# Half weight tiles between the last input slices, the first norm's sums inside the third tile, result banks renumbered, and a new order at the end of attention

## The chip, the core and the metric

The kernel runs on one core of a Trainium2 chip. The metric is the device time of one execution in microseconds. The core has a tensor engine (PE), a vector engine (DVE), an activation engine (ACT), GpSimd (POOL) and a queue engine (SP) that issues most of the loads. Each engine runs its own instructions in the order written, and engines wait for each other by semaphores alone.

## The reference, cut to what matters

One layer for 512 prompt frames and 32 sample frames, which go through every product together as 544 columns:

```python
xn = rms_norm(x, g_mix)
u, q, k, v, gate_a, gate_b = split(xn @ w_in)
A = pool_mixer(u) ; B = stick_breaking_attention(q, k, v)   # 8 heads of 64
x += (sigmoid(gate_a) * (A @ w_pool_up) + sigmoid(gate_b) * (B @ w_sb_up)) @ w_out
x += square(relu(rms_norm(x, g_mlp) @ w_up)) @ w_down
x += sigmoid(rms_norm(x, g_ple) @ w_ple_gate) * (p @ w_ple_proj)
y  = rms_norm(x, g_final)
```

The attention has no softmax. A weight is `exp(log_sigmoid(z) + suffix)`, where `suffix` is the sum of `log_sigmoid(-z)` over the later keys. The sample frames attend over 256 cached keys and their own 32.

## The kernel before

**Numbers and tiles.** Every dense product is made of three: each factor is split into a high and a low part, and high times high, high times low and low times high are summed in PSUM. ACT writes the high part of a weight tile (`w_hi`, 128 x 1024) from the loaded `raw`, DVE the low part (`w_lo`); `split` does this for one tile. A weight tile gives one result of 128 x 544: 8 steps over k, 6 matmuls of 272 columns each (lines 1052, 1055, 1058). `raw` has two places, so SP's load of a tile waits until the split of the tile two before it is done; `w_hi` and `w_lo` have four places.

**Result slots.** PSUM's 8 banks are four slots of two. `result_slot(n)` says in which slot the n-th result lies, and `take(n)` (or `place_for`) makes PE wait until the result before it in that slot has been read (`taken`). The scores of the prompt lie in banks 4 to 6, the sum of weighted values in bank 7, the scores and outputs of the sample frames in banks 4, 5 and 6.

**The start.** SP issues half a tile of weights, inputs 0 and 1, the other half, inputs 2 to 4, the whole of weight tile 1, inputs 5 to 7. ACT makes `a_hi` of each input as it lands (`input_hi`), DVE `a_lo` (`input_lo`); tile 1 is split after input 4. PE follows in tile 0, one k step for each input. Then ACT squares the inputs into two buffers, and DVE adds the squares (`add_square`, first a copy, then seven additions), with the split of tile 2 after the fifth. After tile 1 PE sums the squares over partitions (`stats`); DVE and ACT make `rn` of that, 1 over the root. The results of tiles 0 to 3 are q, k, v and u of head pair 0. DVE multiplies q and k by `rn` first, then cuts q and k into parts, splits tiles 4 and 5, and then comes to v and u. PE's scores wait for v's pass, since v's slot lies under them.

**The end of attention.** After head pair 3 PE does, in order: `pool_part(0)`, the suffix sums of the last head (`sums`), `pool_part` 1 to 3, the last head's `outputs`, the sample frames' scores, a transpose of their values (`N_VS`), `pool_part` 4 and 5, the sample frames' suffix sums, `pool_part(6)`, their outputs, `pool_part(7)`. A `pool_part` is half a tile, four k steps; two of them share a weight tile. `gated` on DVE reads each result. Then come eight half tiles `N_ATT` (the attention's projection), whose results DVE and ACT turn into the operand `b_hi`, `b_lo` of `w_out`, and the results `N_OUT` of `w_out`, each added to x. The first two of these go step by step with `b_lo`. The `up` products follow.

Of the kernel before, what the change touches and what calls it, by code (L numbers as in the profile page):

```python
# [12 lines left out]
P = 128  # L13
# [162 lines left out]
def result_slot(n):  # L176

    return n if n < 3 else n % 4 if n >= N_ATT else n % 2
# [53 lines left out]
def hybrid_step_kernel(nc, w_tiles, x_t, p_t, ck_t, cv, state_t, w_grp, vecs,  # L232
                       y_t, k_t, v_t, pool_t):
    ctx = ExitStack()
    with ctx:
# [157 lines left out]
        half_in = [sem("half_in0"), sem("half_in1")]  # L393
# [107 lines left out]
        def _(sp):  # L501

            first = (("w", 0), ("x", 0), ("x", 1), ("w", 1), ("x", 2), ("x", 3), ("x", 4), ("w", 2), ("x", 5),
                     ("x", 6), ("x", 7))
            for what, n in first:
                if what == "x":
                    sp.dma_start(xt[:, n, :], x_t[n, :, :]).then_inc(x_in[n], 16)
                elif n < 2:
                    part = slice(n * D_MODEL // 2, (n + 1) * D_MODEL // 2)
                    sp.dma_start(raw[:, 0, part], w_tiles[0, :, part]).then_inc(half_in[n], 16)  # L510
                else:
                    sp.dma_start(raw[:, 1, :], w_tiles[1, :, :]).then_inc(raw_in[1], 16)
# [160 lines left out]
        def _(act):  # L673
# [47 lines left out]
            def half(n, done):  # L721
                part = slice(n * D_MODEL // 2, (n + 1) * D_MODEL // 2)
                act.wait_ge(half_in[n], 16)
                act.activation(w_hi[:, 0, :, :].rearrange("p k c -> p (k c)")[:, part], raw[:, 0, part],
                               ACT.Copy).then_inc(done, 1)
# [4 lines left out]
            for k in range(KT):  # L730
# [139 lines left out]
            act.activation(work_s2, work_s2, ACT.Ln, bias=1.0).then_inc(ln_done, 1)  # L870
            split(T_MIX + 3 + AHEAD)
# [158 lines left out]
        def _(pe):  # L1030
# [12 lines left out]
            def dense(base, s, ks, acts, ready=None, weights_ready=None, opens=True, closes=True, at=cols):  # L1043

                for q, (k, wk) in enumerate(ks):
# [11 lines left out]
                    for h in range(2):  # L1057
                        mm = pe.matmul(base[:, h, :], w_lo[:, s, wk, :],  # L1058
                                       at(hi, k, h * HALF, (h + 1) * HALF),
                                       start=False, stop=(closes and q == len(ks) - 1), skip_group_check=True)  # L1060
                return mm
# [84 lines left out]
            def pool_part(m):  # L1146
# [6 lines left out]
                      at=lambda part, g, lo, hi: mean_part(part, g)[:, lo:hi]).then_inc(full, 1)  # L1153

            def pair(i):
                first = isinstance(i, int) and i == 0
                last = isinstance(i, int) and i == PAIRS - 1
                if first:

                    dense(result(0), 0, ALL, A, lambda k: (xlo_done, k + 1),  # L1160
                          lambda k: (half_lo_done, 1) if k < KT // 2 else (wlo_done, 1)).then_inc(full, 1)
                else:
                    tile(0, i)
                tile(1, i)
                if first:
                    pe.wait_ge(const_made, N_CONST)
                    pe.wait_ge(sq_added, KT)
                    stats(None).then_inc(stat0, 1)
                else:
                    sums(1, i - 1)  # L1170
                tile(2, i)
                if first:
                    tile(3, i)
# [36 lines left out]
            pair(PAIRS - 1)  # L1210
            pool_part(0)
# [8 lines left out]
            pe.wait_ge(past_in, 32)  # L1220
            for b in range(2):
                for p in range(PAIRS):
                    pe.matmul(zs_ps[:, b * ZS + p * 2 * DEC:b * ZS + (p + 1) * 2 * DEC],
                              ckt[:, p, P * b:P * (b + 1)], qbd[:, p, :],
                              start=(b == 0 and p == 0), stop=False, skip_group_check=True)
            for p in range(PAIRS):
                mm = pe.matmul(zs2_ps[:, p * 2 * DEC:(p + 1) * 2 * DEC], kst[:, p, :], qbd[:, p, :],
                               start=(p == 0), stop=False, skip_group_check=True)
            mm.then_inc(z_done, 1)
            take(N_VS)  # L1230
            for p in range(PAIRS):
                mm = pe.transpose(psum[0:DEC, 2 * result_slot(N_VS), P * p:P * (p + 1)], vst[:, p, :], ident[:, :])
            mm.then_inc(full, 1)

            pool_part(4)
            pool_part(5)
            pe.wait_ge(spm_done, HEADS * QB + 1)
            tri, one = negtri[:, :].bitcast(F32), negone[:, :].bitcast(F32)
            for b in range(2):
                z = zs_ps[:, b * ZS:(b + 1) * ZS]  # L1240
                pe.matmul(z, tri, work[:, b * ZS:(b + 1) * ZS], start=False, stop=False, skip_group_check=True)
                if b == 0:
                    pe.matmul(z, one, work[:, ZS:2 * ZS], start=False, stop=False, skip_group_check=True)
# [702 lines left out]
```

## Time and profile before

| | us |
|---|---|
| median of 3 runs | 801.84 (801.75 to 803.47) |
| the profiled execution | 800.91 |
| its span, first to last instruction | 799.2 |
| PE busy | 777.9 (97%) |
| DVE busy | 486.4 (61%) |
| ACT busy | 378.0 (47%) |

The span is what the profile shows of the execution; 1.7 us lie around it. A busy PE means that matmuls are in flight, since they overlap: the next one starts before the one before has ended.

### The profile page before, as it was taken

To read this page: it belongs to the slowest core of one execution; us is meant where nothing else is said; L and a number is where in the kernel's file an instruction comes from. 1 tells how busy PE (TensorE), PEld (TensorE's weight loads), DVE (VectorE), ACT (ScalarE), POOL (GpSimd) and SP (SyncE) were. 2 spreads that over 40 slices of the span, in tenths; PEclk is the share of its full clock that TensorE was granted. 3 is DMA by queue.
4 is the path that set the end of the run, shared out by engine and by line. 5 is a ranking of instruction groups with operands and counts; after the bars stand their busy time and mean duration, and the time that the engine had idled before them with its cause. 6 is when DMAs were issued, how large, how long until landed. Compare 5 with 4: busy or idle time off the path is not lost.

```text
span 799.2 us, 14314 instructions
## 1 busy us (share of the span) xinstructions
PE 777.9 (97%) x6066; PEld 768.4 (96%) x6066; DVE 486.4 (61%) x577; ACT 378.0 (47%) x434; POOL 99.5 (12%) x169
## 2 busy tenths in 40 slices
PE   8999999999999999999999999999999999999994
PEld 8899999999998899999999999999999999999993
DVE  6765556555555637777864357523763357677975
ACT  7544534524575443665642155313642245555643
POOL 1040240250250000010001100010001100100001
PEclk9999999999999999999999999999999999999998
DMA  6333231231231115886474856586484856826502
GB/s 233 120 118 109 77 112 52 82 104 54 86 101 54 54 44 190 242 210 177 142 209 129 200 178 179 160 196 173 159 212 125 188 189 179 206 71 161 128 1 112
DMA packets 32953, 110.18 MB, mean 138 GB/s; under 512 B 4480, under 2 KB 4480, under 8 KB 32896
## 3 DMA queue, kind: packets, MB, share of 16 engines
q1 hardware_dynamic: 24624, 84.72, 32.0%
q0 software_dynamic: 6016, 21.04, 14.5%
q10 hardware_dynamic: 2256, 3.60, 1.2%
q8 instruction: 44, 0.72, 0.4%
q14 instruction: 13, 0.11, 0.0%
HBM read 94.33 MB, written 4.52 MB: 124 GB/s over the span
## 4 chain that ended last, share of the span: by engine, by line
PE 89%; DVE 6%; ACT 2%; issue 1%; DMA 1%; SPq 0%; DVEq 0%
PE psum L1308 24%; PE psum L1052 19%; PE psum L1058 19%; PE psum L1055 19%; PE psum L1104 3%; DMA raw<-w_tiles 1%; PE psum L1033 1%; PE psum L1090 1%; PE psum L1091 1%; DVE work L1428 1%; PE psum L1035 1%; PE psum L1034 1%; DVE w_lo L1404 1%; PE psum L1386 1%; PE psum L1120 1%
## 5 line engine op out<-in xcount | busy, mean ns | idle before, releaser
L693 ACT ACTIVATE w_hi<-raw_more 128x1024 fp32r<-128x1024 f32 x84 | 88.7, 1056 | 135.1 <-PE psum L1058 102.6
L1055 PE MATMUL psum<-b_lo,w_hi 128*128 128x272 f32 x688 | 142.0, 288 | 0.0
L1052 PE MATMUL psum<-b_hi,w_hi 128*128 128x272 f32 x672 | 139.0, 288 | 0.0
L1058 PE MATMUL psum<-b_hi,w_lo 128*128 128x272 f32 x672 | 138.9, 288 | 0.0
L1412 DVE TENSOR_TENSOR w_lo<-raw_more,w_hi 128x1024 fp32r<-128x1024 f32 x84 | 102.3, 1222 | 35.6 <-ACT w_hi L693 35.4
L1052 PE MATMUL psum<-a_hi,w_hi 128*128 128x272 f32 x576 | 120.9, 291 | 2.4 <-DVE a_lo L1418 1.7
L1058 PE MATMUL psum<-a_hi,w_lo 128*128 128x272 f32 x576 | 119.1, 288 | 0.0
L1055 PE MATMUL psum<-a_lo,w_hi 128*128 128x272 f32 x576 | 118.8, 288 | 0.0
L1308 PE MATMUL psum<-u_hi,w_hi 128*128 128x272 f32 x560 | 115.9, 288 | 1.0 <-issue 0.9
L1308 PE MATMUL psum<-u_hi,w_lo 128*128 128x272 f32 x560 | 115.7, 288 | 0.0
L1308 PE MATMUL psum<-u_lo,w_hi 128*128 128x272 f32 x560 | 115.5, 287 | 0.0
L1055 PEld LDWEIGHTS psum<-b_lo,w_hi 128*128 128x128 f32 x688 | 108.1, 188 | 0.0
L1052 PEld LDWEIGHTS psum<-b_hi,w_hi 128*128 128x128 f32 x672 | 105.5, 188 | 0.0
L1058 PEld LDWEIGHTS psum<-b_hi,w_lo 128*128 128x128 f32 x672 | 105.1, 189 | 0.0
L1052 PEld LDWEIGHTS psum<-a_hi,w_hi 128*128 128x128 f32 x576 | 90.3, 188 | 3.6 <-DVE a_lo L1418 2.1
L1055 PEld LDWEIGHTS psum<-a_lo,w_hi 128*128 128x128 f32 x576 | 90.5, 188 | 0.0
L1058 PEld LDWEIGHTS psum<-a_hi,w_lo 128*128 128x128 f32 x576 | 90.0, 189 | 0.0
L1308 PEld LDWEIGHTS psum<-u_hi,w_hi 128*128 128x128 f32 x560 | 87.9, 188 | 1.6 <-issue 1.4
L1308 PEld LDWEIGHTS psum<-u_lo,w_hi 128*128 128x128 f32 x560 | 88.4, 188 | 0.0
L1308 PEld LDWEIGHTS psum<-u_hi,w_lo 128*128 128x128 f32 x560 | 87.4, 188 | 0.0
L1681 DVE TENSOR_TENSOR xt<-psum,xt 128x544 f32<-128x544 f32 x40 | 28.9, 723 | 89.3 <-PE psum L1058 89.3
L1404 DVE TENSOR_TENSOR w_lo<-raw,w_hi 128x1024 fp32r<-128x1024 f32 x42 | 53.1, 1264 | 44.1 <-ACT w_hi L685 43.9
(236 smaller groups left out, 1002.6 us busy)
## 6 DMA issues: line engine op xcount, KB each, us to landing
raw_more<-w_tiles SPq DMA_DIRECT2D x84, 512.0 KB, 4.5
raw<-w_tiles SPq DMA_DIRECT2D x67, 512.0 KB, 3.5
raw_more<-w_tiles POOLq DMA_DIRECT2D x16, 512.0 KB, 7.1
raw_more<-raw_more POOLq DMA_DIRECT2D x14, 512.0 KB, 8.7
xt<-x_t SPq DMA_DIRECT2D x8, 272.0 KB, 4.7
y_t<-xt SPq DMA_DIRECT2D x8, 272.0 KB, 2.6
raw<-w_tiles POOLq DMA_DIRECT2D x4, 512.0 KB, 7.6
raw_more<-raw POOLq DMA_DIRECT2D x3, 512.0 KB, 6.5
```

Of the source, the lines that this page charges most:

```text
L693: act.activation(w_hi[:, t % W_RING, :, :].rearrange("p k c -> p (k c)"), src, ACT.Copy)\
L1033: pe.matmul(out, hi, rhi, start=first, stop=False, skip_group_check=True)
L1034: pe.matmul(out, hi, rlo, start=False, stop=False, skip_group_check=True)
L1035: return pe.matmul(out, lo, rhi, start=False, stop=last, skip_group_check=True)
L1052: pe.matmul(base[:, h, :], w_hi[:, s, wk, :], at(hi, k, h * HALF, (h + 1) * HALF), start=(opens and q == 0), stop=False, skip_group_check= ...
L1055: pe.matmul(base[:, h, :], w_hi[:, s, wk, :], at(lo, k, h * HALF, (h + 1) * HALF), start=False, stop=False, skip_group_check=True)
L1058: mm = pe.matmul(base[:, h, :], w_lo[:, s, wk, :], at(hi, k, h * HALF, (h + 1) * HALF), start=False, stop=(closes and q == len(ks) - 1), s ...
L1104: mm = pe.matmul(z, lhs[:, :], part[:, SOF + Z_OFF[c]:SOF + Z_OFF[c] + Z_LEN[c]], start=False, stop=(c == QB - 1), skip_group_check=True)
L1308: mm = pe.matmul(out[:, two, :], w_part[:, t % W_RING, 2 * k + two, :], u_part[:, op, k, :], start=(OPENS[s] and k == 0 and w_part is w_hi ...
L1404: dve.tensor_tensor(w_lo[:, s, :, :].rearrange("p k c -> p (k c)"), raw[:, t % RAW_RING, :], w_hi[:, s, :, :].rearrange("p k c -> p (k c)" ...
L1412: dve.tensor_tensor(w_lo[:, t % W_RING, :, :].rearrange("p k c -> p (k c)"), src, w_hi[:, t % W_RING, :, :].rearrange("p k c -> p (k c)"), ...
L1681: dve.tensor_tensor(halves(xt[:, m, :]), slot(n), halves(xt[:, m, :]), ALU.add).then_inc(taken, 1)
```

## The change

At the start, tile 1 is loaded and split in halves, as tile 0 was: the first half after input 6, the second after input 7. The first addition of squares takes two squares at once and the copy is gone; tile 2 is split after the fourth square. PE goes from tile 1 straight into tile 2 and takes the `stats` behind its second k step. Result 3 (u) lies in slot 0, and v is multiplied right after k. At the end of attention `pool_part(1)` goes ahead of the last head's suffix sums, the transposes of the sample values ahead of that head's outputs, and the sample frames' suffix sums and outputs go between the k steps of `pool_part` 5 and 7. On ACT the high part of the attention's result is made behind the sample frames' logarithms, and one split moves behind `prob_hi`; on DVE the splits move behind one `gated` and `head_out`, and `heads_lo` behind a `gated`. `N_ATT` and `N_OUT` begin in slot 2 instead of slot 1.

```diff
 def result_slot(n):
-    return n if n < 3 else n % 4 if n >= N_ATT else n % 2
+    return (n if n < 3 else 0) if n < 4 else (n - N_ATT + 2) % 4 if n >= N_ATT else n % 2
...
-            first = (("w", 0), ("x", 0), ("x", 1), ("w", 1), ("x", 2), ("x", 3), ("x", 4), ("w", 2), ("x", 5),
-                     ("x", 6), ("x", 7))
+            first = (("w", 0), ("x", 0), ("x", 1), ("w", 1), ("x", 2), ("x", 3), ("x", 4), ("x", 5), ("x", 6),
+                     ("w", 2), ("x", 7), ("w", 3))
...
                 if k == 1:
                     half(1, whi_done)
-                if k == 4:
-                    split(1)
+                if k == 6:
+                    half(2, half_hi_done)
+            half(3, whi_done)
...
             for k in range(KT):
                 square(k, 0)
-                if k == KT // 2:
+                if k == 3:
                     split(2)
...
             split(T_MIX + AHEAD)
-            split(T_MIX + 1 + AHEAD)
             prob(1, PAIRS - 1)
             prob_hi(1, PAIRS - 1)
+            split(T_MIX + 1 + AHEAD)
             split(T_MIX + 2 + AHEAD)
-
-            act.wait_ge(y_done, HEADS)
-            av = a_hi[:, 0:PAIRS * TOK].rearrange("p (k t) -> p k t", k=PAIRS)
-            act.activation(av[:, :, 0:SEQ], ysb[:, :, 0:SEQ], ACT.Copy).then_inc(ybhi_done, 1)
...
             act.activation(work_s2, work_s2, ACT.Ln, bias=1.0).then_inc(ln_done, 1)
+            act.wait_ge(y_done, HEADS)
+            av = a_hi[:, 0:PAIRS * TOK].rearrange("p (k t) -> p k t", k=PAIRS)
+            act.activation(av[:, :, 0:SEQ], ysb[:, :, 0:SEQ], ACT.Copy).then_inc(ybhi_done, 1)
...
+            def first_stats(q):
+
+                if q == 1:
+                    pe.wait_ge(const_made, N_CONST)
+                    pe.wait_ge(sq_added, KT)
+                    stats(None).then_inc(stat0, 1)
...
+                    dense(result(1), 1, ALL, A, None,
+                          lambda k: (half_lo_done, 2) if k < KT // 2 else (wlo_done, 2)).then_inc(full, 1)
+                    weights(2)
+                    dense(result(2), 2, ALL, A, aside=first_stats).then_inc(full, 1)
+                    tile(3, i)
...
             pool_part(0)
+            pool_part(1)
             sums(1, PAIRS - 1)
-            pool_part(1)
             pool_part(2)
             pool_part(3)
+            new_rows()
             outputs(1, PAIRS - 1)
...
+            past_scores()
             pool_part(4)
-            pool_part(5)
...
+            pool_part(5, past_sums)
             pool_part(6)
...
-            pool_part(7)
+            pool_part(7, past_outputs)
...
                 if k == 0:
-                    dve.tensor_copy(acc, e).then_inc(sq_added, 1)
+                    return
+                if k == 1:
+                    dve.tensor_tensor(acc, ev[:, 1, 0:TOK], ev[:, 2, 0:TOK], ALU.add).then_inc(sq_added, 2)
...
                     normed(1, k, i, S1_PER, pair_result(1, i)).then_inc(taken, 1)
+                    normed(2, v, i, S1_PER, pair_result(2, i)).then_inc(taken, 1)
...
             gated(N_POOL[1], 1, 2)
-            split(T_MIX + 1 + AHEAD)
             prob_lo(1, PAIRS - 1)
             gated(N_POOL[2], 2, 3)
+            split(T_MIX + 1 + AHEAD)
             gated(N_POOL[3], 3, 4)
-            split(T_MIX + 2 + AHEAD)
-            head_out(1, PAIRS - 1)
-            heads_lo(1, slice(0, SEQ))
-
             dve.wait_ge(full, N_VS + 1)
             dve.tensor_copy(vsn, psum[0:DEC, 2 * result_slot(N_VS), :]).then_inc(taken, 1)
+            head_out(1, PAIRS - 1)
+            split(T_MIX + 2 + AHEAD)
...
             gated(N_POOL[4], 4, 5)
+            heads_lo(1, slice(0, SEQ))
             gated(N_POOL[5], 5, 6)
```

`past_scores`, `new_rows`, `past_sums` and `past_outputs` hold the same matmuls as the lines that stood there; `past_scores` has one wait more, for the last head's `prob_done`. `dense` calls `aside(q)` behind its k step q. `past_sums` does its first part behind step 1 of `pool_part(5)` and the rest behind step 2; `past_outputs` does two of its four head pairs behind step 0 of `pool_part(7)` and two behind step 1.

## Rows read from the trace of the kernel before

**Rows 1.** The page, part 1: engine, busy us, share of the span, instructions.

```profile
PE 777.9 (97%) x6066; PEld 768.4 (96%) x6066; DVE 486.4 (61%) x577; ACT 378.0 (47%) x434; POOL 99.5 (12%) x169
```

**Rows 2.** Timeline of PE, 12 to 38 us: start, length, engine, line, form [idle before, releaser].

```profile
12.95 0.52 PE L1052 MATMUL psum<-a_hi,w_hi 128*128 128x272 f32 x2 [1.72 <-DVE a_lo L1418]
...
21.64 1.16 PE L1080 MATMUL psum<-work,negone 128*128 128x272 f32 x4 [0.16 <-DVE work L1428]
...
29.09 0.49 PE L1052 MATMUL psum<-a_hi,w_hi 128*128 128x272 f32 x2 [0.27 <-DVE ev L1452]
...
36.29 0.47 PE L1090 MATMUL psum<-b_hi,b_lo 128*128 128x512 f32 x1 [0.95 <-issue]
...
37.97 0.50 PE L1052 MATMUL psum<-a_hi,w_hi 128*128 128x272 f32 x2
```

**Rows 3.** Timeline of ACT, 9 to 14 us.

```profile
9.88 1.06 ACT L685 ACTIVATE w_hi<-raw 128x1024 fp32r<-128x1024 f32 x1 [0.64 <-DMA raw<-w_tiles]
...
13.04 1.21 ACT L709 ACTIVATE ev<-xt 128x544 f32<-128x544 f32 x2 [0.19 <-issue]
```

**Rows 4.** Timeline of DVE, 14 to 38 us.

```profile
14.20 0.43 DVE L1425 COPY work<-ev 128x544 f32<-128x544 f32 x1
...
19.12 2.38 DVE L1428 TENSOR_TENSOR work<-work,ev 128x544 f32<-128x544 f32 x3
...
35.47 0.72 DVE L1452 TENSOR_TENSOR ev<-psum,rn 128x544 f32<-128x544 f32 x1
...
36.98 0.18 DVE L1577 TENSOR_TENSOR upad<-psum,rn 128x32 f32<-128x32 f32 x1
```

**Rows 5.** Windows: length, busy of PE, PEld, DVE, ACT, POOL, clock, DMA share, GB/s.

```profile
7.00:11.00 4.00, 4.00 (x32) 3.80 (x31) 3.08 (x6) 3.32 (x6) 0.00 (x0) 1.00 1.03 399
...
13.00:15.00 2.00, 2.00 (x16) 2.00 (x17) 1.90 (x4) 1.53 (x3) 0.00 (x0) 1.00 0.97 330
```

**Rows 6.** Timeline of PE, 254 to 292 us.

```profile
254.31 0.50 PE L1104 MATMUL psum<-b_hi,negtri 128*128 128x512 f32 x1 [0.58 <-DVE b_lo L1491]
...
266.61 0.50 PE L1118 MATMUL psum<-b_hi 128*128 128x512 f32 x1 [0.26 <-DVE b_lo L1496]
...
270.74 0.50 PE L1052 MATMUL psum<-mean_hi,w_hi 128*128 128x272 f32 x2
...
273.59 0.41 PE L1058 MATMUL psum<-b_hi,w_lo 128*128 128x272 f32 x2
275.52 0.49 PE L1052 MATMUL psum<-mean_hi,w_hi 128*128 128x272 f32 x2 [1.52 <-DVE work L1651]
...
288.79 0.52 PE L1052 MATMUL psum<-mean_hi,w_hi 128*128 128x272 f32 x2
```

**Rows 7.** Timeline of ACT, 261 to 295 us.

```profile
261.40 1.22 ACT L768 ACTIVATE work<-psum 128x1280 f32<-128x1280 f32 x1
...
272.25 0.58 ACT L863 ACTIVATE work<-psum 128x512 f32<-128x512 f32 x1
...
274.62 0.40 ACT L870 ACTIVATE work<-work 32x256 f32<-32x256 f32 x1
...
289.76 5.21 ACT L782 ACTIVATE gates<-gates,vec 128x544 f32<-128x544 f32 x8
```

**Rows 8.** Timeline of DVE, 272 to 325 us.

```profile
272.37 2.29 DVE L1631 TENSOR_TENSOR a_lo<-ysb,a_hi 128x2048 fp32r<-128x2048 f32 x1 [1.98 <-ACT a_hi L859]
...
275.90 0.40 DVE L1654 SCALAR_TENSOR_TENSOR work<-psum,work 32x256 f32<-32x256 f32 x1
...
323.55 0.72 DVE L1676 TENSOR_TENSOR b_lo<-gates,b_hi 128x544 fp32r<-128x544 f32 x1 [0.72 <-ACT b_hi L885]
```

**Rows 9.** Timeline of PE, 364 to 366 us: the first `up` product.

```profile
365.05 0.48 PE L1308 MATMUL psum<-u_hi,w_hi 128*128 128x272 f32 x2 [0.86 <-issue]
```

**Rows 10.** Timeline of DVE, 361 to 365 us: last operands, last result of `w_out`.

```profile
361.68 0.73 DVE L1691 TENSOR_TENSOR u_lo<-h_of,u_hi 128x544 fp32r<-128x544 f32 x1
...
364.23 0.72 DVE L1681 TENSOR_TENSOR xt<-psum,xt 128x544 f32<-128x544 f32 x1 [1.82 <-PE psum L1058]
```

More of the change, by code:

```diff
@@ L1060, in dense @@
                                        start=False, stop=(closes and q == len(ks) - 1), skip_group_check=True)
+                    if aside is not None:
+                        aside(q)
                 return mm
@@ L1210, in _, with past_scores @@
             pair(PAIRS - 1)
+            def past_scores():
+                pe.wait_ge(past_in, 32)
+                pe.wait_ge(prob_done, HEADS)
+                for b in range(2):
+                    for p in range(PAIRS):
+                        pe.matmul(zs_ps[:, b * ZS + p * 2 * DEC:b * ZS + (p + 1) * 2 * DEC],
+                                  ckt[:, p, P * b:P * (b + 1)], qbd[:, p, :],
+                                  start=(b == 0 and p == 0), stop=False, skip_group_check=True)
+                for p in range(PAIRS):
+                    mm = pe.matmul(zs2_ps[:, p * 2 * DEC:(p + 1) * 2 * DEC], kst[:, p, :], qbd[:, p, :],
+                                   start=(p == 0), stop=False, skip_group_check=True)
+                mm.then_inc(z_done, 1)
@@ new lines, in new_rows, with past_sums @@
+            def new_rows():
+                take(N_VS)
+                for p in range(PAIRS):
+                    mm = pe.transpose(psum[0:DEC, 2 * result_slot(N_VS), P * p:P * (p + 1)], vst[:, p, :], ident[:, :])
+                mm.then_inc(full, 1)
+            tri, one = negtri[:, :].bitcast(F32), negone[:, :].bitcast(F32)
+            def past_sums(q):
+                if q == 1:
+                    pe.wait_ge(spm_done, HEADS * QB + 1)
+                if q in (1, 2):
+                    b = q - 1
+                    z = zs_ps[:, b * ZS:(b + 1) * ZS]
+                    pe.matmul(z, tri, work[:, b * ZS:(b + 1) * ZS], start=False, stop=False, skip_group_check=True)
+                    if b == 0:
+                        pe.matmul(z, one, work[:, ZS:2 * ZS], start=False, stop=False, skip_group_check=True)
+                    pe.matmul(z, one[0:DEC, :], work_s2, start=False, stop=True, skip_group_check=True)
+                if q == 2:
+                    pe.matmul(zs2_ps, tri[0:DEC, 0:DEC], work_s2, start=False, stop=True,
+                              skip_group_check=True).then_inc(c_done, 1)
@@ new lines, in past_outputs @@
+            def past_outputs(q):
+                if q == 0:
+                    pe.wait_ge(pm_done, HEADS * QB + 1)
+                    pe.wait_ge(taken, N_VS + 1)
+                if q in (0, 1):
+                    for p in (2 * q, 2 * q + 1):
+                        o = os_ps[:, p * 2 * DEC:(p + 1) * 2 * DEC]
+                        c = slice(p * 2 * DEC, (p + 1) * 2 * DEC)
+                        for b in range(2):
+                            pe.matmul(o, cvn[:, b, P * p:P * (p + 1)], work[:, b * ZS:(b + 1) * ZS][:, c],
+                                      start=(b == 0), stop=False, skip_group_check=True)
+                        mm = pe.matmul(o, vsn[:, P * p:P * (p + 1)], work_s2[:, c], start=False, stop=True,
+                                       skip_group_check=True)
+                    if q == 1:
+                        mm.then_inc(o_done, 1)
@@ L1226, in _ @@
[L1226 to L1233, printed above, removed]
-            pool_part(4)
-            pool_part(5)
@@ L1237, in _ @@
[L1237 to L1243, printed above, removed]
-                pe.matmul(z, one[0:DEC, :], work_s2, start=False, stop=True, skip_group_check=True)
```

77 lines of the change are left out of this document (25 added, 52 removed).

## The prediction

> **What bounds the kernel now.** I read the page first: PE is busy for 97% of the span [rows 1], so time can only be won where PE stands still, or lost where it is made to. I therefore went through PE's timeline from end to end for rows with an idle time in brackets. Two stretches that the change touches hold most of them: the start, where PE waits 1.72 us at 12.95 for `a_lo`, 0.16 for the last added square, 0.27 for k's pass and 0.95 before the scores [rows 2], and the end of attention with 0.58, 0.26 and 1.52 [rows 6]. A third stands at the first `up` product, 0.86 at 365.05 [rows 9], which the change reaches only through slot numbers. For each I looked in the timelines of DVE and ACT at what came last, since removing one wait shows the next one. Behind the first `up` product PE has almost no idle time until its work ends; what is won earlier should reach the end as it is. A bracket counts from the end of a modelled matmul. A pair of matmuls starts 0.25 after the one before it, so the wait at 275.52 cost 275.52 - (273.59 + 0.25) = 1.68 rather than 1.52 [rows 6]: 0.16 more than the bracket. I add 0.16 to each.
>
> **The start.** Tile 1's weights, 512 KB, stood ahead of input 5 in SP's queue: ACT waits 0.64 for them and takes 1.06 for the split [rows 3], DVE takes its low part after that, and only then does `a_lo` of input 5 follow, for which PE waits. Now inputs 5 and 6 pass the weights. The queue moved 399 GB/s there [rows 5], so 272 KB takes 0.7 us and 512 KB takes 1.3. Tile 1 lands at 9.88, so input 4 landed near 8.5 and input 5 near 9.2, when ACT is about free. With 0.75 for a pass on either engine `a_lo` of inputs 5, 6 and 7 is ready near 10.9, 11.6 and 13.0, and the second half of tile 1 near 13.6. PE runs through k step 5, waits half a microsecond before step 7, and ends tile 0 1.4 us sooner, at 13.9. Tile 1 ends at 19.9, two k steps of tile 2 at 21.4.
>
> The gain is then held up by DVE. The squares start on ACT at 13.04 as before, since ACT's two DMA issues (`w_grp`, the state) still wait for the last transfer [rows 3]. The copy (0.43) goes [rows 4], but the first addition must wait for the second square, till about 14.4, and frees both buffers only when it ends at 15.1; the next square comes then and the next addition at 15.9. Six more additions at 0.82 each and the split of tile 2 (about 1.15) end near 21.85. Before they ended at 19.12 + 2.38 = 21.50 [rows 4]. So I take 0.35 later, with 0 below and 0.8 (one step of the loop) above as bounds. From here to u's pass DVE does the same work in another order with hardly a pause; it ended at 36.98 + 0.18 = 37.16 [rows 4] and ends at 37.5.
>
> That is what counts, for result 3 now lies in slot 0 and tile 4 needs this slot. With v's pass (0.72, at 35.47 [rows 4]) moved ahead the scores no longer wait: the wait of 0.95 at 36.29 [rows 2] goes, the scores start near 34.9, and with the transposes end near 36.5. Tile 4 then waits for u until 37.6; it started at 37.97 [rows 2]. **Start: -0.35**, between -0.7 (additions as before) and +0.45 (0.8 later). Of the 3.1 us of waits in PE's start [rows 2] nearly all is won and spent again in front of tiles 3 and 4.
>
> A rule speaks against halving the tile: the Trainium skill, page "DMA: Bandwidth & Descriptors", section "Anatomy of one DMA", gives each transfer a fixed cost of about 2 us beside its bytes. The trace has 272 KB inputs running through one queue at 399 GB/s [rows 5], so these costs overlap there. By the rule, paid in line, my estimate for the second half is 2 us later and the start about +0.9 instead of -0.35.
>
> **The end of attention.** `pool_part(1)` fills the wait of 0.58 before the last head's suffix sums, which then start at about 256.6 without one. Their exponential started only at 261.40 [rows 7], because ACT stood at a split that waits for `pool_part(1)`. With the split behind `prob_hi` the exponential follows the sums at about 259.6. So `b_lo` of the weights is there near 264.8, before `pool_part(3)` ends at 265.4. DVE makes `gated` 2 after it, near 265.4, so the transposes, in the same slot, wait some 0.1; the wait of 0.26 at 266.61 goes. Outputs, sample scores and transposes took 270.74 - 266.61 = 4.13 [rows 6] and start near 265.5, so `pool_part(4)` runs from 269.6 and, with 3.1 for its length (270.74 to 273.84 [rows 6]), ends near 272.65.
>
> `pool_part(5)` waited at 275.52 for `vsn` [rows 6], which stood behind `heads_lo` (2.29, itself idle 1.98 for ACT's high part [rows 8]). Now `vsn` comes before `head_out` and is done near 267.9. This wait goes. What is late next is the sample's own chain: six ACT steps from 272.25 to 274.62 + 0.40 = 275.02 [rows 7], so 2.8 us, then DVE until 275.90 + 0.40 = 276.30 [rows 8] and one mask of POOL of half a microsecond. With the scores done near 269.7 it ends near 274.4, and PE wants it behind k step 1 of `pool_part(5)`, at 274.15: a wait of 0.2. From the start of `pool_part(5)` to that of `pool_part(7)` was 288.79 - 275.52 = 13.27 [rows 6]; the same matmuls and one more half tile (12 pairs at 0.25, so 3.0) give 16.3, and `pool_part(7)` ends near 289.3 instead of 291.8. The sample's weights come in time: ACT's split behind `pool_part(5)` ends near 280.7, exponentials and mask take 1.3, and PE asks near 283.1. The first `N_ATT` needs `heads_lo(2)`, 1.4 us behind the sample's outputs; these end 1.5 before `pool_part(7)`, so this costs 0 to 0.2.
>
> Sum: the three brackets 2.36 + 3 x 0.16 = 2.84 won. Lost again: 0.1 at the transposes, 0.2 at the suffix sums, 0.1 at `N_ATT`, and four more changes between small and large matmuls, which I price at 0.07 each, half of what a restart costs in a timeline (0.16 above): 0.3. **End: -2.15**, between -2.7 (nothing lost again) and -0.8 (the sample's chain as late behind its scores as to give back 1.3).
>
> **The slots.** The first `up` product lies in slot 0. Its last tenant was the last result of `w_out`, which DVE read until 364.23 + 0.72 = 364.95 [rows 10], and PE started at 365.05 [rows 9]. With `N_OUT` turned by one the last tenant is the result before that, read 6 us earlier. The product's last k step needs `u_lo` of that earlier result, ready at 361.68 + 0.73 = 362.4 [rows 10], before PE is there. The next product, in slot 1, comes 3 us later and has its slot by then. **Slots: -1.0** (0.86 + 0.16), with 0 above if an operand or ACT's copy of that first product is late in its place, and no more below, since the wait is all there is.
>
> **The rest at nothing.** Weight loads are issued by SP behind the splits; the split of tile 36 moves from ahead of 261.40 [rows 7] to DVE's place near 265.4, which sends the load of tile 38 some 4 us later, but that tile is split behind `pool_part(5)`, near 279.7. The new wait for `prob_done` in the sample scores is met 6 us before.
>
> **Sum.** -0.35 - 2.15 - 1.0 = -3.5 us: span 795.7 instead of 799.2, execution 797.4 instead of 800.91. The median of the runs lies 0.9 above the profiled execution, so the forecast is 801.84 - 3.5 = **798.3**. About 0.2% (1.6 us) is what a measurement of this kernel can tell from no change.
>
> **Rivals.**
> *The sample's chain takes over.* The suffix sums sit inside `pool_part(5)`, so if the mask is 1.3 us later, PE stops there as it did at 275.52. For it: the whole chain is serial over three engines and my margin is negative by 0.2. Against: all its steps have rows. It gives 799.6.
>
> *The gates become the bound.* After `N_ATT` DVE and ACT need until 323.55 + 0.72 = 324.27 for the last `b_lo` [rows 8], starting with sigmoids at 289.76 [rows 7]. PE asks for it at 291.8 + 24 + 10.5 = 326.3 (eight half tiles, then seven steps of two tiles at 0.75 each): 2.0 in hand. The sigmoids come 0.95 earlier, PE 2.5 earlier, so 0.5 is left. If my estimate of the sigmoids is 1.3 off, PE waits 0.8: 799.1.
>
> *The halves land late.* If the second half comes a tile's transfer (1.3 us) later, DVE's additions start 0.5 to 0.6 later: start +0.2, 798.9. By the rule of the page above it would be 799.5.
>
> *Nothing comes out.* A later stage that runs by its loads would swallow what PE wins: 801.0 to 801.8. For it: DMA is at its fullest between 316 and 364. Against: PE's waits there and before name DVE and ACT, not loads [rows 6, 9].
>
> *Slower.* PE now has two waits of over 1 us within ten, before tiles 3 and 4. If the clock fell there to 1.2 GHz, one tile of 6 us takes 12: 798.3 + 6 = 804.3. It decides from about 0.9 of a tile at the low level. The trace speaks against: right after the wait of 1.72 at 12.95 the granted clock is 1.00, with 16 matmuls in 2.00 us [rows 2, 5].
>
> **Chances.** The forecast 0.70, sample's chain 0.10, gates 0.04, halves 0.04, nothing 0.07, slower 0.05. The forecast's own range is 797.2 to 799.5; with the first three rivals and the bounds of the terms (-4.4 with all at their lower end; upward one term failing outright, +1 to 2) the range is 796.9 to 800.6. Faster by over 0.2% (below 800.2): 0.70 + 0.10 + 0.04 + 0.04, less 0.03 for several terms short at once, 0.85; within 0.2%: 0.10; slower: 0.05.
>
> **What would show it.** In the profile after: no wait at k step 5 of tile 0; the `stats` inside tile 2 near 21.9; the scores right behind tile 3 with a wait before tile 4 ending near 37.6; no wait at `pool_part(5)`'s start and less than 0.5 inside it; the first `up` product without a wait, its place some 3.5 us earlier than 365.05. The prediction fails if tile 4 starts after 38, if PE waits over a microsecond inside `pool_part` 5 or 7, or if one is found between `N_ATT` and the end of the `w_out` steps.

## The result and the profile after

The changed kernel takes 796.76 us in the median of 4 runs (796.64 to 797.34), the kernel before 802.4 (801.75 to 803.47, 4 runs): ratio 0.993, interval 0.9913 to 0.9947. That is 5.6 us, where 3.5 were forecast. The profiled execution took 797.34 with a span of 795.6, so 3.6 below the span of before, and the forecast span was 795.7. The two answers differ by 2 us, and that difference is the subject of the experiments.

PE's timeline after, the rows that answer to [rows 2], [rows 6] and [rows 9] (start, length, engine, line, form [idle before, releaser]):

```profile
14.12 0.52 PE L1051 MATMUL psum<-a_hi,w_hi 128*128 128x272 f32 x2 [0.37 <-DVE a_lo L1441]
...
23.00 1.16 PE L1081 MATMUL psum<-work,negone 128*128 128x272 f32 x4 [0.34 <-DVE work L1452]
...
29.82 0.49 PE L1051 MATMUL psum<-a_hi,w_hi 128*128 128x272 f32 x2 [1.16 <-DVE ev L1559]
...
35.91 0.40 PE L1091 MATMUL psum<-b_hi,b_lo 128*128 128x512 f32 x1
...
38.55 0.49 PE L1051 MATMUL psum<-a_hi,w_hi 128*128 128x272 f32 x2 [0.80 <-DVE upad L1603]
...
251.04 0.49 PE L1051 MATMUL psum<-mean_hi,w_hi 128*128 128x272 f32 x2 [0.33 <-issue]
...
257.14 0.40 PE L1105 MATMUL psum<-b_hi,negtri 128*128 128x512 f32 x1
...
274.63 0.59 PE L1246 MATMUL psum<-work,negtri 128*128 128x256 f32 x2
...
276.21 0.52 PE L1051 MATMUL psum<-b_hi,w_hi 128*128 128x272 f32 x2
...
283.39 0.55 PE L1264 MATMUL psum<-work,cvn 128*128 128x64 f32 x4
...
285.18 0.52 PE L1051 MATMUL psum<-b_lo,w_hi 128*128 128x272 f32 x2
...
289.45 0.41 PE L1051 MATMUL psum<-a_hi,w_hi 128*128 128x272 f32 x2
...
361.54 0.43 PE L1331 MATMUL psum<-u_hi,w_hi 128*128 128x272 f32 x2
```

The first `pool_part` and the first `N_ATT` in the trace of before, to set beside 251.04 and 289.45:

```profile
250.48 0.49 PE L1052 MATMUL psum<-mean_hi,w_hi 128*128 128x272 f32 x2 [0.33 <-issue]
...
291.91 0.41 PE L1052 MATMUL psum<-a_hi,w_hi 128*128 128x272 f32 x2
```

The reader is to see three things. The start is as drawn in kind: the scores follow tile 3 without a wait, and tile 4 then waits for u. But tile 4 starts at 38.55, 0.58 later than before, because the loads landed late in this execution: the last `a_lo` lets PE on at 14.12, where the forecast had 13.0. Behind the row at 251.04, up to 361.54, not one row has a wait. The first `pool_part` stands 0.56 later than before (250.48), the first `up` product 361.54 against 365.05, 3.51 earlier, so the stretch between them is 4.07 shorter. Of this 1.05 is the slot's wait (the first `N_ATT` is already 2.46 earlier), and 3.02 is the end of attention: from the first `pool_part` to the first `N_ATT` it takes 38.41 where it took 41.43. From tile 4 to the first `pool_part` both traces take 212.5, and from the first `up` product to the end of the span 434.1, so what is won in one stretch is not lost in the next.

### The profile page after: what moved, and what is told of

The parts are those of the page before. It is cut to its first block, busy times and chain, and to the rows that moved or that the text cites. A ratio compares the mean times of both kernels' runs of the same rounds, so it can differ in the third digit from the quotient of the medians.

```text
span 795.6 us, 14317 instructions
## 1 busy us (share of the span) xinstructions
PE 777.5 (98%) x6066; PEld 768.5 (97%) x6066; DVE 484.7 (61%) x574; ACT 378.2 (48%) x435; POOL 99.7 (13%) x169
## 4 chain that ended last, share of the span: by engine, by line
PE 90%; DVE 5%; ACT 2%; issue 1%; DMA 1%; SPq 1%; DVEq 0%; ACTq 0%
PE psum L1331 24%; PE psum L1051 19%; PE psum L1057 19%; PE psum L1054 19%; PE psum L1105 3%; DMA xt<-x_t 1%; PE psum L1032 1%; PE psum L1121 1%; PE psum L1034 1%; PE psum L1033 1%; PE psum L1119 1%; PE psum L1409 1%; PE psum L1092 1%; DVE work L1452 1%; PE psum L1091 1%
## 5 line engine op out<-in xcount | busy, mean ns | idle before, releaser
L1427 DVE TENSOR_TENSOR w_lo<-raw,w_hi 128x1024 fp32r<-128x1024 f32 x41 | 51.5, 1256 | 45.0 <-ACT w_hi L683 44.8
```

Source lines behind the costliest of these rows:

```text
L1427: dve.tensor_tensor(w_lo[:, s, :, :].rearrange("p k c -> p (k c)"), raw[:, t % RAW_RING, :], w_hi[:, s, :, :].rearrange("p k c -> p (k c)" ...
```

## The experiments

**The parts, one by one.** The start alone (with the slot of u), the slot numbers of `N_ATT` and `N_OUT` alone, and the end of attention with these numbers but the old start:

```diff
-    return n if n < 3 else n % 4 if n >= N_ATT else n % 2
+    return (n if n < 3 else 0) if n < 4 else n % 4 if n >= N_ATT else n % 2       # start alone
+    return n if n < 3 else (n - N_ATT + 2) % 4 if n >= N_ATT else n % 2           # slots; end and slots
```

> The start's part of the change alone: halves of tile 1, additions of squares, stats inside tile 2, u's slot, v's pass moved. The profiles of before and after put tile 4 at 37.97 and at 38.55, so 0.6 later. Theory A (the profiled execution of before was one with early loads; its usual execution loses about 1.5 us more at the start, which the new order of loads hides): the median is 1.0 to 2.0 us below before. Theory B (the two profiles show the start as it usually is, and the rest of the 5.6 us lies in the end of attention and the slots): the median is 0 to 0.8 us above before. Theory C (the medians of the two kernels were taken on different occasions and differ by chance): like B here, and the parts together give about 3.6.

> Only the numbering of the slots of the attention projection and of w_out. All theories: the wait of 0.86 at the first up product is gone, and the median is 1.0 us below before; if the attention projection's second half tile waits for the sample's outputs in banks 6 and 7, the gain is smaller and such a wait stands near 295.

> The end of attention and the slot numbers, with the start as before. Theories A and C: 4.0 to 4.1 us below before (3.0 for the end of attention and 1.05 for the slots, as the two profiles place the first attention projection and the first up product). Theory B: 5.6 to 6.2 below, since the start gives nothing.

| | median us | lowest, highest | ratio to before, interval |
|---|---|---|---|
| before (23 runs beside these) | 802.56 | 800.97, 804.77 | |
| start alone | 801.70 | 800.76, 804.07 | 0.9999 (0.9987 to 1.0011) |
| slots alone | 801.55 | 799.86, 803.59 | 0.9985 (0.9973 to 0.9998) |
| end and slots | 797.23 | 797.09, 798.37 | 0.9937 (0.9924 to 0.9951) |

The ratios and intervals are the record's own estimate, which is not the quotient of the two medians shown. Theory A falls: the start alone gives nothing like 1.5 us. So does C, since 23 new executions of before have nearly the same median (802.56) as its first four. The end and the slots give 5.3 where the traces show 4.07, a little short of what B expects. What none of the theories had is the spread: every kernel with the old end scatters over more than 3 us, the one with the new end over 1.3. The profiled execution of the run with only new slots was the longest of its twelve (803.59), so it can be looked at. Its PE timeline at the first `pool_part`, at the last of the sample's outputs (L1254, L1256) with the first k step of `pool_part(7)` behind them, and at the first `N_ATT` (295.53):

```profile
251.22 0.49 PE L1052 MATMUL psum<-mean_hi,w_hi 128*128 128x272 f32 x2 [0.33 <-issue]
...
288.58 0.79 PE L1254 MATMUL psum<-work,cvn 128*128 128x64 f32 x4
289.30 0.69 PE L1256 MATMUL psum<-work 32*128 32x64 f32 x2
289.92 0.82 PE L1052 MATMUL psum<-mean_hi,w_hi 128*128 128x272 f32 x2
290.54 0.66 PE L1055 MATMUL psum<-mean_lo,w_hi 128*128 128x272 f32 x2
290.99 0.65 PE L1058 MATMUL psum<-mean_hi,w_lo 128*128 128x272 f32 x2
...
295.53 0.54 PE L1052 MATMUL psum<-a_hi,w_hi 128*128 128x272 f32 x2
295.91 0.41 PE L1055 MATMUL psum<-a_lo,w_hi 128*128 128x272 f32 x2
296.16 0.41 PE L1058 MATMUL psum<-a_hi,w_lo 128*128 128x272 f32 x2
```

The same execution's windows (length, busy of PE, PEld, DVE, ACT, POOL, granted clock, DMA share, GB/s):

```profile
288.00:289.00 1.00, 1.00 (x9) 0.86 (x8) 0.00 (x0) 0.00 (x0) 0.00 (x0) 0.99 0.00 0
289.00:290.00 1.00, 1.00 (x6) 0.77 (x4) 0.00 (x0) 0.00 (x0) 0.00 (x0) 0.50 0.00 0
...
294.00:295.00 1.00, 1.00 (x6) 1.00 (x6) 0.00 (x0) 1.00 (x3) 0.00 (x0) 0.50 0.00 0
295.00:296.00 1.00, 1.00 (x7) 1.00 (x6) 0.17 (x1) 1.00 (x2) 0.00 (x0) 0.60 0.00 0
296.00:297.00 1.00, 1.00 (x10) 1.00 (x9) 0.56 (x1) 1.00 (x2) 0.00 (x0) 1.00 0.00 0
```

From the fourth pair's outputs on, PE runs at a granted clock of 0.50, 1.2 of its 2.4 GHz, until about 295.8. A pair of large matmuls then starts 0.45 after the one before it (290.54 to 290.99) and not 0.25 (295.91 to 296.16). No row has a wait, and PE is busy in all of each window: a row of waits would never show it. What it costs can be read off: from the first `pool_part` to the first `N_ATT` this execution takes 295.53 - 251.22 = 44.31, and the first profile of before, with the same matmuls and waits there, 41.43, so 2.88. That profile had 1.00 in these windows. So theory D came up: in some executions the clock falls behind the sample's outputs, and the new end removes that.

**Wait or block?** The new end takes away two things ahead of that place: the wait of 1.52 at the start of `pool_part(5)` [rows 6], and the solid blocks of small matmuls, which now lie between k steps. Before without the wait (`heads_lo(1)` behind the sample's `gated`), after with the blocks whole again, after with a wait put back (`vsn` copied late), and after once more beside them:

```diff
-            heads_lo(1, slice(0, SEQ))                                         # no wait: moved behind gated(N_POOL[4], 4, 5)
...
-            pool_part(5, past_sums)                                            # blocks
-            pool_part(6)
-            pool_part(7, past_outputs)
+            pool_part(5); past_sums(1); past_sums(2)
+            pool_part(6); past_outputs(0); past_outputs(1)
+            pool_part(7)
...
-            dve.wait_ge(full, N_VS + 1)                                        # wait: both lines moved behind the sample's softplus
-            dve.tensor_copy(vsn, psum[0:DEC, 2 * result_slot(N_VS), :]).then_inc(taken, 1)
```

> The kernel before with one move on DVE: the low part of the attention's result behind the reading of pool_part(4), so that the copy of the sample values comes earlier and the wait of 1.52 at pool_part(5) goes; the small matmuls stay in two blocks. All theories: executions at full clock are 1.7 us faster than those of before (799.5 where before has 801.2). Theory W (the low clock of TensorE near 290 comes from the wait of 1.5 us): no execution is slower by more than 0.6 than the quickest but for the start, and the median is 2.5 to 3 below before. Theory B (it comes from the blocks of small matmuls of the sample frames): half of the executions still lose 1.5 to 3.5 us, mean clocks of 0.990 to 0.994, and the median is 1.7 below before. Theory WB (only from both together): as W.

> The changed kernel with the sample's suffix sums and outputs each in one block again, behind pool_part 5 and ahead of pool_part 7; no wait is added. Theory W: like the changed kernel, 796.5 to 797, all executions within 0.8. Theory B: half of the executions lose 1.5 to 3.5 us, the median 798 to 799. Theory WB: like W.

> The changed kernel with the copy of the sample values moved behind the sample's softplus on DVE, so that pool_part(5) waits 1.5 to 1.8 us at its start; the small matmuls stay spread. All: executions at full clock at about 798.4. Theory W: half of the executions lose 1.5 to 3.5 us more, the median 799 to 801. Theory B: all within 0.8, the median 798.4. Theory WB: like B.

> The changed kernel as it is, beside the others: 796.7 in the median, all executions within 0.8 us under every theory. If the narrow spread of its first four executions was chance, some of these lose 1.5 us and more.

The mean granted clock is known for every execution, not only for the profiled ones, so the last column counts those at 0.993 or less of full speed (the others have 0.994 to 0.996). The count is a lower bound, for a short low stretch can hide in a mean of 0.994, as one does in a profile further down:

| | median us | lowest, highest | ratio to before, interval | clock 0.993 or less |
|---|---|---|---|---|
| before (17 runs beside these) | 802.72 | 801.02, 803.54 | | 9 of 17 |
| before without the wait | 801.02 | 799.56, 802.43 | 0.9976 (0.9968 to 0.9985) | 5 of 12 |
| after, blocks whole | 797.62 | 796.74, 799.45 | 0.9941 (0.9926 to 0.9956) | 3 of 6 |
| after, with a wait | 798.39 | 798.11, 798.91 | 0.995 (0.9938 to 0.9962) | 0 of 6 |
| after | 796.71 | 796.57, 796.92 | 0.9929 (0.9917 to 0.9941) | 0 of 6 |

In the profile of before without the wait nothing waits from 267.28 to 365.49, its block of outputs runs from 284.01 to 287.70, and the windows behind it are these:

```profile
286.00:288.00 2.00, 2.00 (x14) 1.73 (x14) 0.20 (x1) 0.00 (x0) 0.00 (x0) 1.00 0.00 0
288.00:290.00 2.00, 2.00 (x13) 2.00 (x12) 1.40 (x4) 1.55 (x4) 0.00 (x0) 0.64 0.00 0
290.00:292.00 2.00, 2.00 (x11) 2.00 (x11) 0.00 (x0) 2.00 (x5) 0.00 (x0) 0.50 0.00 0
```

The clock falls with no wait ahead of it for 20 us. In after with a wait, PE's timeline shows the wait, of nearly the old length; the windows of this profile have 1.00 behind it, and none of the six executions has a mean of 0.993 or less:

```profile
274.12 0.49 PE L1051 MATMUL psum<-mean_hi,w_hi 128*128 128x272 f32 x2 [1.41 <-DVE work L1679]
```

This wait costs its own length and a little more, 798.39 - 796.71 = 1.68, and brings no spread (0.8). The whole blocks bring it back. The windows of after with whole blocks (the outputs run from 281.73 to 285.60 here):

```profile
284.00:286.00 2.00, 2.00 (x12) 1.68 (x12) 0.28 (x1) 0.00 (x0) 0.00 (x0) 0.79 0.00 0
286.00:288.00 2.00, 2.00 (x10) 2.00 (x10) 1.31 (x3) 1.65 (x4) 0.00 (x0) 0.50 0.00 0
```

**Which block?** Only the outputs whole, only the suffix sums whole, and the kernel before once more for its profile:

```diff
-            pool_part(7, past_outputs)                          # outputs whole
+            past_outputs(0); past_outputs(1); pool_part(7)
...
-            pool_part(5, past_sums)                             # sums whole
+            pool_part(5); past_sums(1); past_sums(2)
```

> The changed kernel with the sample's outputs in one block ahead of pool_part(7) and its suffix sums still spread. Theory O (the block of 64-column matmuls of the outputs lowers the clock): as with both blocks, half of the executions lose 1 to 3 us, median 797.3 to 798.5, and the profile shows 0.50 behind that block where it catches such an execution. Theory S (the suffix sums are what matters): all executions within 0.8 of 796.7.

> The changed kernel with the sample's suffix sums in one block behind pool_part(5) and its outputs still spread. Theory O: all executions within 0.8 of 796.7. Theory S: some lose 1 to 3 us. If neither this nor the run with the outputs in a block shows slow executions, it takes both blocks.

> The kernel before once more, for its profile. About six of ten of its executions so far were over 802 at a mean clock of 0.990 to 0.994. In such a one the windows show the clock at 0.50 for some us behind the block of the sample's outputs (near 290) or behind the first long wait (near 14), and nowhere else but at the end; in a quick one at neither place.

| | median us | lowest, highest | ratio to before, interval | clock 0.993 or less |
|---|---|---|---|---|
| before (11 runs beside these) | 802.54 | 801.03, 804.57 | | 6 of 11 |
| outputs whole | 798.35 | 796.60, 798.98 | 0.9948 (0.9932 to 0.9965) | 4 of 6 |
| sums whole | 796.65 | 796.53, 796.88 | 0.9929 (0.9914 to 0.9943) | 0 of 6 |

It is the outputs, matmuls of 64 columns for 3.68 us without a large one between them. The suffix sums, of 256 columns and 3.38 us whole, do nothing of the kind. The sample's scores, of 64 columns too, run for 2.44 us in one piece (267.57 to 270.01 in the first profile of after), and no profile shows a low clock there. In outputs whole the two levels stand apart: two executions at 796.60 and 796.77, four from 798.25 to 798.98; its profile is of a quick one, so the place of the low clock is not seen in this kernel. And the kernel before, profiled again at 803.65, shows in its windows what its first profile did not:

```profile
288.00:290.00 2.00, 2.00 (x15) 1.66 (x14) 0.00 (x0) 0.00 (x0) 0.00 (x0) 0.98 0.00 0
290.00:292.00 2.00, 2.00 (x10) 2.00 (x10) 1.47 (x4) 1.26 (x3) 0.00 (x0) 0.50 0.00 0
292.00:294.00 2.00, 2.00 (x13) 2.00 (x13) 0.13 (x1) 2.00 (x4) 0.00 (x0) 0.66 0.00 0
```

The mean clock of this execution is 0.994, so the counts above miss it. Its first `pool_part` and its first `up` product:

```profile
251.67 0.49 PE L1052 MATMUL psum<-mean_hi,w_hi 128*128 128x272 f32 x2 [0.33 <-issue]
...
367.73 0.49 PE L1308 MATMUL psum<-u_hi,w_hi 128*128 128x272 f32 x2 [0.86 <-issue]
```

Between them lie 116.06; the first profile took 365.05 - 250.48 = 114.57 for that. So 1.49 of the 2.74 between the two executions is this stretch; the rest lies before it, where its inputs came later (251.67 against 250.48: 1.19).

**The spreading alone.** The kernel before with the new slots, its old waits and whole sums, and only the outputs spread over `pool_part(7)`:

```diff
-            for p in range(PAIRS):            # the sample's outputs
...
-            pool_part(7)
+            pool_part(7, past_outputs)
```

> The run with only the slot numbers changed, and of the end of attention one thing more: the sample's outputs go behind k steps 0 and 1 of pool_part(7). All waits and the suffix sums stay as before. If the block of the outputs is the whole cause of the low clock in the kernel before, the executions lie together, 799.8 to 801.0 instead of 799.86 to 803.59, with mean clocks of 0.994 and more, and the median is 800.2 instead of 801.55: 1.3 us from the clock alone. If the waits of 1.52 and 1.72 lower it too, some executions still lose 1 to 3 us.

It takes 800.21 (799.95 to 801.15, 12 runs), ratio 0.9971 (0.9959 to 0.9983), and not one of its twelve executions is at 0.993 or less. With the slots alone it was 801.55 (799.86 to 803.59), eight of twelve. The lowest time is the same and the long ones are gone, as theory D has it. Its windows at the place:

```profile
288.00:292.00 4.00, 4.00 (x29) 3.73 (x30) 0.90 (x4) 0.70 (x2) 0.00 (x0) 1.00 0.00 0
292.00:296.00 4.00, 4.00 (x34) 4.00 (x33) 1.32 (x2) 4.00 (x7) 0.00 (x0) 1.00 0.02 4
```

Over all kernels: with the outputs in one block, 54 of 116 executions are at 0.993 or less (the single one profiled at 803.65 left out); with the outputs spread, 1 of 50. That one is the profiled execution of the end and slots (798.37; its five others 797.09 to 797.41), and its low stretch is elsewhere, behind the wait of 1.73 that ends at 13.71, the old one of the start, as its windows show:

```profile
12.00:13.00 1.00, 0.00 (x0) 0.00 (x0) 1.00 (x2) 1.00 (x3) 0.00 (x0) 1.00 0.64 261
...
14.00:15.00 1.00, 1.00 (x8) 1.00 (x8) 1.00 (x3) 0.93 (x2) 0.00 (x0) 0.71 0.84 270
15.00:16.00 1.00, 1.00 (x6) 1.00 (x5) 0.90 (x3) 0.57 (x1) 0.00 (x0) 0.50 1.02 418
```

**DVE's order at the start.** Tile 4 of after waits for u [38.55 in the rows above], and u's pass stands on DVE behind the split of tile 5. The next kernel puts u ahead of it, and the variance ahead of the split of tile 3. The one after that also copies the first square, as before, rather than adding two at once:

```diff
+            dve.wait_ge(stat0, 1)
+            variance(psum[:, 6:8, 0:HALF], var_done)
             split(3)
-            dve.wait_ge(stat0, 1)
-            inverse_rms(psum[:, 6:8, 0:HALF], 1, var_done)
+            root_step(1)
...
-                split(AHEAD + 2, i, S1_PER)
                 if not first:
+                    split(AHEAD + 2, i, S1_PER)
...
                 if first:                                # behind u's pass
+                    split(AHEAD + 2)
...
                 if k == 0:                               # from here: second kernel only
-                    return
-                if k == 1:
-                    dve.tensor_tensor(acc, ev[:, 1, 0:TOK], ev[:, 2, 0:TOK], ALU.add).then_inc(sq_added, 2)
+                    dve.tensor_copy(acc, ev[:, 1, 0:TOK]).then_inc(sq_added, 1)
```

> The changed kernel with two moves on DVE in the first head pair: u's pass ahead of the split of tile 5, and the variance ahead of the split of tile 3. If DVE's order is what holds tiles 3 and 4 in the changed kernel (waits of 1.16 and 0.80), the wait ahead of tile 4 goes, the one ahead of tile 3 falls by about 0.3, and the median is 0.8 to 1.2 us below the changed kernel, so 6.4 to 6.8 below before. Rival: tile 4 then waits for something else (the split of tile 4, the scores) and the gain is under 0.4.

> The quicker version (u's pass and the variance moved) with the first addition of squares as before: a copy of the first square, then seven additions. If the prediction's step holds (the first addition waits for the second square and lets both buffers go only at its end, which costs 0.35 at the last added square), the squares are added 0.3 to 0.45 us earlier, tile 3's wait falls by as much, and the median is 0.3 to 0.45 below 795.37. Rival: the copy (0.43) costs as much as it frees, and the median is within 0.15 of 795.37.

| | median us | lowest, highest | ratio to before, interval |
|---|---|---|---|
| after, u first | 795.37 | 794.99, 795.56 (5 runs) | 0.9912 (0.9897 to 0.9928) |
| u first and the copy | 794.81 | 794.54, 795.11 (5 runs) | 0.9905 (0.9888 to 0.9921) |

PE's waits in the start of after, in the profile taken beside the experiments, and the end of u's pass on DVE:

```profile
29.05 0.49 PE L1051 MATMUL psum<-a_hi,w_hi 128*128 128x272 f32 x2 [1.16 <-DVE ev L1559]
37.78 0.49 PE L1051 MATMUL psum<-a_hi,w_hi 128*128 128x272 f32 x2 [0.81 <-DVE upad L1603]
...
37.45 0.18 DVE L1603 TENSOR_TENSOR upad<-psum,rn 128x32 f32<-128x32 f32 x1
```

The same of u first, where tile 4 has no wait:

```profile
29.05 0.49 PE L1051 MATMUL psum<-a_hi,w_hi 128*128 128x272 f32 x2 [0.82 <-DVE ev L1560]
...
36.74 0.50 PE L1051 MATMUL psum<-a_hi,w_hi 128*128 128x272 f32 x2
...
36.31 0.18 DVE L1604 TENSOR_TENSOR upad<-psum,rn 128x32 f32<-128x32 f32 x1
```

With u first DVE ends u's pass at 36.31 + 0.18 = 36.49 instead of 37.63, tile 4 starts at 36.74 instead of 37.78, 1.04 earlier; the two profiled spans are 793.8 and 794.9, and the medians lie 1.34 apart, a little more than the 0.8 to 1.2 that I expected. The copy lets the additions run sooner; DVE's timeline with it, and then of u first without it:

```profile
14.69 0.44 DVE L1447 COPY work<-ev 128x544 f32<-128x544 f32 x1 [0.37 <-ACT ev L707]
...
18.79 3.21 DVE L1450 TENSOR_TENSOR work<-work,ev 128x544 f32<-128x544 f32 x4
```

```profile
15.12 0.73 DVE L1449 TENSOR_TENSOR work<-ev 128x544 f32<-128x544 f32 x1 [0.91 <-ACT ev L707]
...
19.21 3.20 DVE L1452 TENSOR_TENSOR work<-work,ev 128x544 f32<-128x544 f32 x4
```

They end at 22.00 instead of 22.41, tile 3 starts at 28.62 instead of 29.05, and the medians differ by 0.56, where 0.3 to 0.45 were expected. My expectation that tile 3's wait would shrink was wrong: it stayed 0.82, because everything around it moved up together. This kernel is the fastest of all: 1.9 below the change as it was made.

## Why the prediction was right and wrong

The steps add up along the medians: before 802.6 (68 runs beside the experiments), with the slots 801.55, with the outputs spread 800.21, with the rest of the end 797.23, with the start 796.7. So slots -1.05, clock -1.34, rest of the end -2.98, start -0.5. The first two of these medians hang on how many executions happened to run at the low clock. At full clock the quick executions say the same of the slots and show that the spreading moves nothing else: 801.2 for before (those at 0.995 or 0.996), 800.1 for the slots alone (the four at 0.994 or more), 800.2 with the outputs spread, 797.2, 796.7. From 801.2 to 796.7 are 4.5, where the forecast had 3.5; the rest of what the medians show is the clock.

**The slots: right.** "Slots: -1.0", measured -1.05 in the trace; the medians differ by 1.0 as well, with an interval from 0.2 to 2.2. The row at 361.54 has no wait, and the first `N_ATT` lies 2.46 earlier than before, the `up` product 3.51.

**The start: right in size, partly by other ways.** "Start: -0.35", measured -0.5 (and -0.2 between the executions of the start alone at 0.995 or 0.996, 801.0 in the median, and those of before, 801.2). The traces say the same: tile 4 starts at 37.97, 38.24, 38.68, 38.71 and 39.16 with the old start, and at 37.67 to 38.55, 38.00 in the median, in the seven profiles with the new one as it was made. The waits stand where they were drawn, in front of tiles 3 and 4, and for the reasons given: in after's first profile the additions end at 22.86, u's pass at 38.41. Both are about a microsecond later than forecast, since the last `a_lo` lets PE on at 14.12 and not 13.0; but this was that execution's loads, the one beside the experiments had its additions end at 22.09 and tile 4 at 37.78, 0.2 from the forecast 21.85 and 37.6. "The prediction fails if tile 4 starts after 38" was therefore a bad mark: in one profile the arrival of the inputs moves it by more than the whole term. The copy that the change removes is worth keeping, which the forecast saw only from one side: it had the first addition wait for the second square and priced that at 0.35 later; putting the copy back gives 0.4 in the trace.

**The end: the right steps, too small a sum.** "End: -2.15, between -2.7 (nothing lost again) and -0.8", measured 3.02 in the trace and 2.98 in the medians. The three waits went, 2.84 as priced. The term "Lost again" of 0.7 was nothing: no wait at the transposes, none at the suffix sums, none at `N_ATT`, and the "four more changes between small and large matmuls, which I price at 0.07 each" come out even. The spread sums take (276.21 - 274.63) and 1.70, together 3.28 instead of 3.38; the spread outputs 1.79 twice (285.18 - 283.39), 3.58 instead of 3.68; but the pair of large matmuls behind each small block takes about 0.35 to the next one rather than 0.25, and there are two more such places, four instead of two. So it shows in the whole stretch too: 38.41 from the first `pool_part` to the first `N_ATT`, 38.37 with the sums whole, and 38.41 in the quick execution with the outputs whole. Pricing a change of shape inside a running stream by half of a restart was the mistake. The rest of the 3.02 is nearly all in the last head's suffix sums: without the wait ahead of them they take 2.70 (257.14 to 259.84) instead of 2.80.

**The base: the step that failed.** "The median of the runs lies 0.9 above the profiled execution, so the forecast is 801.84 - 3.5" treats the 0.9 as something that lies around every execution and stays. It was in part the inputs of that one execution, which came early: of the five profiles that have the old start, at full clock there, it has the earliest tile 4 (37.97, the others 38.24 to 39.16), and from tile 4 to the first `pool_part` every trace takes 212.5. And it was in part a cost of the kernel before: the profiled execution was one of those at full clock (0.996, 800.91), and at least 30 of the 68 later ones were not. Those at 0.995 or 0.996 have a median of 801.2, those at 0.992 of 802.81, those at 0.990 of 804.33; the 20 at 0.994 lie on both sides, 801.02 to 803.76. The change takes the low ones away, so the sum should have been made against executions at full clock: 801.2 - 1.05 - 2.98 - 0.5 = 796.7. The clocks of the three executions behind the 801.84 are not known; that their 0.6 above 801.2 was the clock's is argued from the 68. Against that, the forecast of 798.3 is 0.6 too high by its base, 0.8 by the end and 0.2 by start and slots. Either of the first two alone would have left the time in the range. Its lower end of 796.9 is not what the terms give: with all of them at their lower ends, 801.84 - 4.4 is 797.4. That the span came out as forecast, 795.6 for 795.7, is no success: there the inputs came 0.9 late and the end was 0.9 better.

**The rivals.** The sample's chain and the gates did not become waits: not one row behind 251.04, up to 361.54, has one. "Nothing comes out" falls with the 434.1 behind the `up` product in both traces. The halves were not late: ACT took the second half of tile 1 right behind the last input, without waiting for a load, in both profiles of after (this is the one beside the experiments):

```profile
12.38 0.64 ACT L723 ACTIVATE w_hi<-raw 128x512 fp32r<-128x512 f32 x1
...
13.21 0.69 DVE L1481 TENSOR_TENSOR w_lo<-raw,w_hi 128x512 fp32r<-128x512 f32 x1
```

Its low part is ready at 13.90, where the forecast had 13.6, so nothing like 2 us paid in line showed. In the Trainium skill, page "DMA: Bandwidth & Descriptors", section "Anatomy of one DMA", that figure is fitted for transfers that GpSimd issues; SP issues these.

"Slower" named the right mechanism, the clock at 1.2 GHz, on the wrong side: it sat in the kernel before and the change took it out. It also had the wrong trigger. Waits of 1.16 and 0.80 in the new start have a clock of 1.00 behind them in both profiles of after, and none of its ten executions has a mean of 0.993 or less. "The trace speaks against: right after the wait of 1.72 at 12.95 the granted clock is 1.00" rested on one execution; another, with that same wait, has 0.50 behind it.

What is only argued: why a block of 64-column matmuls lowers the clock in about half of the executions and not in the others. The runs show the place, the matmuls and the price, and that neither the wait ahead of it nor the suffix sums are needed. They do not separate what it is about this block: its columns, its length or its operands.

## What to carry to other kernels

Look at the spread and the mean granted clock of several executions before a profile's time is taken as the base: a kernel whose executions scatter by half a per cent has a cost in it that the one profiled may not show. Where such a low clock follows a run of small matmuls, lay them between the k steps of a large product; this cost nothing here, and took 1.34 us off the median of twelve executions by itself. And order a vector engine's passes by who waits: a split whose tile comes much later belongs behind the pass that the next tile needs.

## What was not expected of the hardware

TensorE's granted clock fell to 0.50 with PE busy in 2.00 of 2.00 us and no wait in its rows, behind a block of 64-column matmuls of 3.68 us, and stayed there for about 3 to 7 us at a cost of 1.5 to 2.9. The Trainium skill, page "TensorE: Matmul & The Clock Gate", section "Part 1: The HAM clock gate", says that the clock has two levels and that a gate sets it by how busy the engine was. The trace agrees on the two levels, 0.50 and 1.00, and one low stretch did stand behind a wait, at the start. But the wait of 1.41 at 274.12 left all six mean clocks at 0.994 or more, while with the block, which the rows call busy, 54 of 116 were at 0.993 or less: a busy share read from the rows does not tell which level the next stretch will get.
